# When the next weights are split around the norms of the second block

### Which function is being tuned?

```python
for l in range(2):
    h = rms_norm(x, g_pre_mix[l]) * (1.0 + scale_m) + shift_m
    proj = h @ w_in[l] + b_in[l]                       # 1024 x 1280: q, k, v, u
    mix = concat([attention(q, k, v), pool(u)]) @ w_out[l]
    x = x + gate_m * rms_norm(mix, g_post_mix[l])
    h = rms_norm(x, g_pre_ffn[l]) * (1.0 + scale_f) + shift_f
    f = (silu(h @ w_gate[l]) * (h @ w_up[l])) @ w_down[l]   # 1024 x 2816, 2816 x 1024
    x = x + gate_f * rms_norm(f, g_post_ffn[l])
```

### What does the change do?

The diff lowers the look-ahead to one piece while the last products of any feed-forward over two token groups run, and while those of the second block's output projection run. The second block's mixer looks ahead at nothing until the features of both token groups are turned (`t.ahead = 0`, then `AHEAD`, which is 2, and `look_ahead()`), so the two pieces of queries are split behind them. The second block's feed-forward goes back to two pieces after token 1's features, and VectorE's `norm_and_add` splits the feed-forward's second piece by name between token 0's features and `add(1)`.

```diff
--- before.py
+++ after.py
@@ -797,8 +797,7 @@
                             down(i - 2, parts, ys, read)
                         elif i == len(todo) + 1:
                             both = [down_weights(i - 3), down_weights(i - 2)]
-                            if last_features is not None:
-                                t.ahead = 1
+                            t.ahead = 1
                             for tt in range(nt):
                                 for n in range(2):
                                     if tt and n and last_features is not None:
@@ -909,10 +908,13 @@
 
                 v_bank = t.take(("v2", l))
                 features(xn3, here, lambda tt, k: ("modulated", l, 0, tt), (0,))
+                t.ahead = 0
                 read, parts = piece(("kv2", l), full_piece(w, 512))
                 wf = full(parts)
                 values(0)
                 features(xn3, here, lambda tt, k: ("modulated", l, 0, tt), (1,))
+                t.ahead = AHEAD
+                t.look_ahead()
                 t.then_inc(values(1), ("full", ("v2", l)))
                 bank = t.take(("k2", l))
                 t.then_inc(project_features(wf, 0, here, bank, 0), ("full", ("k2", l)), read)
@@ -1062,11 +1065,16 @@
                     two_ways(t, lambda: sparse_experts(l), lambda: dense_experts(l))
                     t.ahead = AHEAD
             for l in range(DEPTH):
+                def turn_modulated(tt, half):
+                    if half == 0:
+                        features(xn3, (l, "ffn2"), lambda tt, k: ("modulated", l, 1, tt), (tt,), "high")
+                        if tt:
+                            t.ahead = AHEAD
+
                 second_mixer(l, (l, "mix2"))
                 feed_forward(f"ffn2_{l}", ("ffn2", l), NT, [(a["w_gate"][l], a["w_up"][l], a["w_down"][l])],
                              lambda net, k, tt: stat_tokens(k, tt), lambda net, tt, k: ("hT", (l, "ffn2"), tt, k), "high", "low",
-                             lambda i: None,
-                             lambda tt, half: None if half else features(xn3, (l, "ffn2"), lambda tt, k: ("modulated", l, 1, tt), (tt,), "high"))
+                             lambda i: None, turn_modulated)
 
 
         def landed(p):
@@ -2022,6 +2030,8 @@
                 gated(1, 1)
                 if then:
                     features(stage, None, (0,))
+                    if stage[1] == "ffn2":
+                        v.split_ahead(("ffn2", stage[0]), 2)
                 add(1)
                 if then:
                     scale(1)
```

### What does the profiler show before the change?

How to read it: one execution, slowest core, us unless ns; L and a number is a source line. 1 busy time by engine, 2 the same in 40 slices (tenths; PEclk the granted TensorE clock), 3 DMA queues, 4 the chain that set the end, 5 groups by cost and what they waited for, 6 DMA issues and landing times.

```text
span 2156.1 us, 25645 instructions
## 1 busy us (share of the span) xinstructions
PE 2090.1 (97%) x10570; PEld 1711.0 (79%) x10570; DVE 1549.9 (72%) x1534; ACT 1192.1 (55%) x1267; POOL 54.0 (3%) x89
## 2 busy tenths in 40 slices
PE   7999999999999999999999999999978999899998
PEld 6877678888877778888888888888767888787887
DVE  5766766556767768999898999989866544566544
ACT  5544354445444457777777777777634444344343
POOL 0000000000000000000000000000010000000000
PEclk9999999999999999999999999999979999899999
DMA  8675675655666759999999999999943475434551
GB/s 311 235 260 221 240 238 176 205 176 205 246 229 250 249 197 346 361 363 366 346 365 367 354 357 363 365 368 366 369 154 117 159 254 177 145 98 146 187 194 59
DMA packets 370071, 549.04 MB, mean 255 GB/s; under 512 B 21270, under 2 KB 295574, under 8 KB 363030
## 3 DMA queue, kind: packets, MB, share of 16 engines
q1 hardware_dynamic: 365488, 536.53, 72.3%
q10 hardware_dynamic: 4460, 10.80, 1.4%
HBM read 546.13 MB, written 1.15 MB: 254 GB/s over the span
## 4 chain that ended last, share of the span: by engine, by line
PE 92%; DVE 5%; ACT 2%; issue 1%; DMA 0%; POOL 0%; SPq 0%; POOLq 0%; DVEq 0%; ACTq 0%
PE bank L441 86%; PE bank L469 2%; PE bank L528 2%; DVE wlo L1088 1%; ACT whi L1082 1%; DVE xn L1637 1%; DVE gate_tanh L1633 0%; PE bank L568 0%; PE bank L963 0%; DMA raw<-in_w_in 0%; PE bank L558 0%; DVE scoresB L1647 0%; PE bank L937 0%; PE bank L534 0%; DVE hTlo L1562 0%
## 5 line engine op out<-in xcount | busy, mean ns | idle before, releaser
L1088 DVE TENSOR_TENSOR wlo<-raw,whi 128x2048 fp32r<-128x2048 f32 x461 | 1050.9, 2285 | 377.4 <-ACT whi L1082 375.1
L1082 ACT ACTIVATE whi<-raw 128x2048 fp32r<-128x2048 f32 x461 | 881.4, 1913 | 450.3 <-PE bank L441 378.1
L441 PE MATMUL bank<-whi,hThi 128*128 128x512 f32 (+2 forms) x1104 | 438.0, 397 | 14.9 <-DVE hTlo L1562 8.1
L441 PE MATMUL bank<-whi,hTlo 128*128 128x512 f32 (+2 forms) x1104 | 429.8, 389 | 0.0
L441 PE MATMUL bank<-wlo,hThi 128*128 128x512 f32 (+2 forms) x1104 | 429.8, 389 | 0.0
L441 PEld LDWEIGHTS bank<-whi,hThi 128*128 128x128 f32 x1104 | 213.2, 193 | 82.1 <-issue 32.8
L441 PE MATMUL bank<-whi,slots_hi 128*128 128x512 f32 x704 | 274.5, 390 | 0.0
L441 PE MATMUL bank<-whi,slots_lo 128*128 128x512 f32 x704 | 274.3, 390 | 0.0
L441 PE MATMUL bank<-wlo,slots_hi 128*128 128x512 f32 x704 | 274.0, 389 | 0.0
L441 PEld LDWEIGHTS bank<-whi,hTlo 128*128 128x128 f32 x1104 | 213.3, 193 | 42.2
L441 PEld LDWEIGHTS bank<-wlo,hThi 128*128 128x128 f32 x1104 | 213.6, 193 | 39.7 <-issue 0.5
(11 more groups left out here) (307 smaller groups left out, 2250.7 us busy)
## 6 DMA issues: line engine op xcount, KB each, us to landing
raw<-in_moe_w SPq DMA_DIRECT2D x352, 512.0 KB, 6.0
raw<-in_moe_w SPq DMA_DIRECT2D x88, 1024.0 KB, 7.6
raw<-in_w_in SPq DMA_DIRECT2D x72, 1024.0 KB, 7.1
raw<-in_ada_w SPq DMA_DIRECT2D x48, 1024.0 KB, 7.0
raw<-in_ffn_w SPq DMA_DIRECT2D x44, 512.0 KB, 4.7
raw<-in_w_gate SPq DMA_DIRECT2D x44, 512.0 KB, 3.7
raw<-in_w_up SPq DMA_DIRECT2D x44, 512.0 KB, 4.7
raw<-in_w_down SPq DMA_DIRECT2D x22, 1024.0 KB, 4.9
```

The source lines that it names most:

```text
L441: m = mm(dst, l_, r_, start=start and i == 0, stop=stop and i == len(pairs) - 1)
L1082: s.then_inc(s.unit.activation(split_slot(whi, p)[:, 0:n], slot_of_ring(raw, p, NRAW)[:, 0:n], ACT.Copy), ("hi", p), sem="weights_hi")
L1088: e.then_inc(e.unit.tensor_tensor(split_slot(wlo, p)[:, 0:n], slot_of_ring(raw, p, NRAW)[:, 0:n], split_slot(whi, p)[:, 0:n].bitcast(F32), ...
```

### How fast was the old version?

| what | value |
|---|---|
| time, median of 3 | 2157.28 us (2156.91 to 2162.06) |
| the profiled execution's own time; its span | 2157.92 us; 2156.1 us |
| mean granted clock | 0.981 |
| busy, share of the span | TensorE 97%, VectorE 72%, ScalarE 55%, GpSimd 3% |
| chain that ended last | TensorE 92%, VectorE 5%, ScalarE 2% |
| second block, first layer's mixer starts | about 1572 us |
| its feed-forward starts | about 1668 us |
| second layer's mixer starts | about 1863 us |
| its feed-forward starts | about 1957 us |
| granted clock 1576.2 to 1590 us, 1863 to 1880 us | 0.50 |
| granted clock 1957 to 1961, 1961 to 1965, 1965 to 1974 us | 0.57, 0.58, 1.00 |
| 24 products of L441 (128x512) at full clock | 5.5 us |

### What did the forecast say?

TensorE's products were taken to fill 97% of the span, with the second block's four norms within reach. Terms -1.2, -0.9 and +0.5 gave -1.6 us, to 2155.7; forecast 2155.9 us, range 2152.5 to 2160.0.

### Faster or slower?

The edit hardly moved the run time (-0.17%).

| | before | after |
|---|---|---|
| time, median of 15 | 2157.83 us (2156.66 to 2162.06) | 2155.26 us (2151.17 to 2159.61) |
| ratio after / before | | 0.9983, 95% interval 0.9976 to 0.9989 (2.4 to 5.2 us faster) |
| profiled execution: own time; span | 2157.92; 2156.1 us | 2155.86; 2154.1 us |
| mean granted clock | 0.981 | 0.983 |

What follows compares the result with a forecast made beforehand.

Steps and rivals of the forecast that it cites:

- First mixer: -1.2 us: Second block's first mixer: two low parts, 4.49 us, go behind the high features, ready at 1582.55; 1.2 us faster.
- The pieces were in time for the queries: First mixer: the queries' pieces are needed only after 24 value and 48 key products, so they are ready in time.
- Norm before the second mixer: -0.9 us: Before the second mixer: low part goes behind the low features, high part leaves the squares' front; token 1's values 0.9 us earlier.
- 0.5 had been allowed: Before the second mixer: taking the high part out ahead of the squares gives up to 0.5 us more.
- Norms before the feed-forwards: +0.25 us each: Before both feed-forwards: second piece's splits, 1.9 and 2.3 us, delay token 1's addition; its products 0.25 us later, twice.
- The start of token 0's work: Before both feed-forwards: without the 1.92 us high part, squares and token 0's features start some 1.9 us earlier.
- The rival: Both feed-forwards: TensorE's idle time in token 0's products halves the clock, up to 22 us more; slower by over 0.3%: 0.06.

### Why was the prediction right or wrong?

The prediction said no measurable change, 1.4 us faster than the 2157.3 us it started from, in a range of 2152.5 to 2160.0. The change made the kernel 2.4 to 5.2 us faster (ratio 0.9983), with a median of 2155.26 us. That is within 0.3% and inside the range, but the sum was short: it forecast 1.6 us from the four norms of the second block, and their rows show 4.65 (a norm is the stretch from TensorE's last product of one stage to token 1's first product of the next; the first one starts at token 0's transposes). That the forecast of 2155.9 lies 0.6 us from the median is in part luck: the sum missed 3 us, and the single times of one kernel scatter by 5 to 8 us.

**The main cause.** The change shortens each of the four norms, by 1.17, 0.88, 1.46 and 1.14 us. At the two mixers, splits of later pieces no longer stand between a norm's own instructions. Before the two feed-forwards the change pays only because the old order paid for TensorE's clock. There TensorE used to wait 3.68 us ahead of token 0's transposes; the granted clock then fell to half (1.2 GHz), and token 0's 24 products, 7.4 to 7.8 us instead of 5.5, held up token 1. With the second piece's high part gone from ahead of the squares, TensorE waits 1.33 us, its first transposes run at full clock, and the norm is set by a chain over VectorE. What shows it are four cases. The splits of before: 15.58 and 15.85 us, and 13.95 once that wait was filled with products whose results are overwritten (that kernel took 0.9980 of the time of before). The splits of after: 14.70 and 14.71 us, and the same to within 0.01 with the waits filled. With the clock held in both, the change would lose 0.75 us at each of these two norms.

**First mixer: -1.2 us by taking two low parts from in front of token 1's low features. Right.** It measured 1.17 us, and 1.17 again with only the mixer's look-ahead changed. The pieces were in time for the queries, as foreseen, though with less room: 24 value and 24 key products (128x256) stand ahead of the first query, not 48 key products. Its piece's low part ended at 1591.1 us, and the key products began at 1591.2.

**Norm before the second mixer: -0.9 us. Right in kind, too small.** It measured 1.46 us. The low part behind the features gave only 0.3 (14.69 to 14.42 us with only the mixer's look-ahead changed). The high part taken out ahead of the squares gave 1.0 (13.71 us with only the look-ahead in the last products lowered), where 0.5 had been allowed. The missing half is GpSimd: its small operation for the root took 0.68 us while VectorE wrote a low part, and 0.19 us after. In the profile of the changed kernel token 0's transposes there took 1.73 us instead of 1.94 besides, part of them at full clock. How much of them runs at full clock changes from one kernel to the next: with the same instructions at this norm two other kernels took 1.06 us for them, and 12.7 us for the norm.

**Norms before the feed-forwards: +0.25 us each. Wrong; this is the step that failed.** The prediction priced the chain over VectorE, with the second piece's low part ahead of token 1's addition, and held that price against the old norm as if VectorE set that one too. The order does cost what was feared, and more: 14.70 us against 13.95 for the old order once the clock holds, 0.75 us. But the old norm was TensorE's. Its chain went through 24 products at half clock for most of their time and straight into token 1's transposes, and it took 15.58 and 15.85 us. The start of token 0's work was undersized too. The prediction moved it up by 1.9 us, the length of the high part. It came 2.35 us earlier, as GpSimd's 0.49 us came back here too, and the eight transposes behind a wait of 1.33 us then took 1.09 us instead of 1.92 to 1.97. The two terms measured -0.88 and -1.14 instead of +0.25.

**The rival, a clock at half for 24 to 48 products more in each feed-forward, up to 2179 us. Didn't happen in the changed kernel.** It expected new idle time inside token 0's products. The profile shows none there. The new waits are ahead of token 1's transposes, 1.19 and 1.33 us. The granted clock is at half for the first products of token 0, as it was before the change, but for fewer of them, and the chain over VectorE is longer than those products; token 1's products run at full clock. The danger was real in kind. With the changes in the mixer and in the feed-forward's last products left out, token 0's products ran at full clock, TensorE waited 0.8 us in the middle of them, and at the second of the two norms the clock fell behind them: seven of token 1's products ran at half clock, and the rest of the kernel took 187.9 us instead of 186.5. So 1.4 us, more than the norm's own gain of 1.1, can go there in one execution. How often it does was not measured.

**What the totals hide.** With only the mixer's look-ahead changed the ratio was 0.9998, and with only what acts on the norms before the feed-forwards (the look-ahead in the output projection and the split by name) 0.9997, each 0.0009 either way: the time of an execution can't resolve one or two microseconds here, since untouched stretches move by more. The start of the second block lay between 1572.0 and 1576.2 us in eight profiles. The norms before the feed-forwards, counted in each profile, can: 14.70 or 14.71 us in all six places with the new order, 15.28 to 16.74 in the six with the old one and its wait not filled. They don't count what the clock costs behind a norm.

**What the parts need of each other.** The split by name on VectorE is not a refinement: without it the norms before the feed-forwards took 18.0 and 18.3 us, and no gain was left (ratio 1.0004, from 0.9995 to 1.0013). And looking ahead to one piece in the last products, put in alone, made the kernel slower (1.0029), as it stayed in force through the second mixer's queries, whose stage took 8 us more.

### What carries over to other kernels?

Before pricing a reordering on one engine, ask which engine sets the stretch now. Here token 1's transposes began the moment token 0's products ended, so a shorter wait ahead of those products was worth more than the splits moved on VectorE. A look-ahead is state: wherever it is lowered, find the line that raises it again. And where the time scatters by more than the gain, count the stretch itself in every profile, together with the stretch behind it.

### What did the runs show of the hardware?

**A wait of TensorE costs clock behind it, and where the clock falls varies.** Windows of the kernel before over its last norm (us, busy PE, PEld, DVE, ACT, POOL, granted clock, DMA share, GB/s): behind the wait of 3.68 us the clock is at half for 6 to 7 us and comes back while token 0's products run.

```profile
1956.00:1958.00 2.00, 0.55 (x3) 0.55 (x4) 1.88 (x2) 0.00 (x0) 1.83 (x4) 0.89 0.63 190
1958.00:1960.00 2.00, 1.37 (x7) 0.98 (x6) 0.69 (x1) 1.19 (x2) 0.08 (x1) 0.50 0.81 334
1960.00:1962.00 2.00, 1.98 (x5) 1.63 (x6) 1.86 (x2) 0.00 (x1) 0.00 (x0) 0.50 0.00 0
1962.00:1964.00 2.00, 2.00 (x7) 1.54 (x6) 1.34 (x2) 1.85 (x3) 0.53 (x2) 0.50 0.00 0
1964.00:1966.00 2.00, 2.00 (x9) 1.65 (x8) 1.76 (x2) 1.10 (x1) 0.21 (x1) 0.90 0.00 0
```

After the change the transposes keep the full clock, and it is at half for about 3 us.

```profile
1954.00:1956.00 2.00, 1.09 (x8) 0.86 (x8) 1.22 (x3) 1.16 (x3) 0.88 (x3) 0.97 0.00 0
1956.00:1958.00 2.00, 1.69 (x4) 1.43 (x5) 1.00 (x3) 1.72 (x1) 0.00 (x0) 0.50 0.00 0
1958.00:1960.00 2.00, 2.00 (x7) 1.59 (x7) 2.00 (x2) 0.00 (x0) 0.00 (x0) 0.68 0.00 0
```

With the same code in three kernels the norms before the feed-forwards took 15.28 to 16.74 us, behind a wait of 3.67 or 3.68 us each time. The Trainium skill, "TensorE: Matmul & The Clock Gate", Part 1: The HAM clock gate, says of a kernel's start that how many of the same kernel's products run cold varies from run to run. The scatter here, in the middle of a kernel, is of that kind.

**GpSimd waits for a VectorE instruction with two SBUF inputs to end.** GpSimd's first operation behind the squares of x, in the kernel before:

```profile
1954.76 0.68 POOL L2233 TENSOR_SCALAR small<-small 128x1 f32<-128x1 f32 x1 [4.46 <-ACT pooled L1405]
...
1956.32 1.12 POOL L2233 TENSOR_SCALAR small<-small 128x1 f32<-128x1 f32 x1
```

They end at 1955.44 and 1957.44; VectorE's low part ran from 1953.10 for 2.29 us, to 1955.39, and its shift from 1956.11 for 1.28 us, to 1957.39. In the changed kernel the first one begins while VectorE is at the scaling's end and then at a product that reads a bank, and takes 0.19 us:

```profile
1951.95 0.19 POOL L2243 TENSOR_SCALAR small<-small 128x1 f32<-128x1 f32 x1 [2.59 <-ACT pooled L1413]
```

The Trainium skill, "GPSIMD Engine Reference", 1. Specifications, says that GpSimd shares its SBUF interfaces with VectorE, in contention with instructions that have two SBUF inputs. The traces agree, and price it: 0.49 us (0.68 against 0.19) on the chain at each of the last three norms of the kernel before. The longest such operation there, 1.28 us from 1570.79, lasts as long as the shift of VectorE from 1570.74. No run took only this contention away.
